# Transformer chain on one core: another order of columns, row squares and splits at two layer entries, and a gating norm placed inside the local attention

### What does this kernel compute?

```python
def even_mixer(x, ...):                     # first layer of the first block
    a_out = sliding_window_sink_attention(q, k, v, sinks)
    b_out = chunked_spatial_gating(gelu(bu), gelu(bv), sgu_ln_g, sgu_ln_b, sgu_w, sgu_b)
    return concatenate([a_out, b_out]) @ w_out

def chunked_spatial_gating(u, v, ln_g, ln_b, w_s, b_s):
    vg = layer_norm(v by 8 groups of 64, ln_g, ln_b)
    mixed = einsum('gts,bnsgc->bntgc', tril(w_s), vg) + b_s
    return u * mixed

def second_block(x, c, ctx, ...):
    for i in range(2):
        h = modulate(rmsnorm(x, norm1_g[i]), sh1, sc1)
        hc = modulate(rmsnorm(xc, norm1_g[i]), csh1, csc1)
        y, yc = (diff_attention, gqa_attention)[i](h, hc, ...)   # keys, values from context and latents
        x = x + g1 * y
        x = x + g2 * swiglu(modulate(rmsnorm(x, norm2_g[i]), sh2, sc2), ...)
        if i == 0:
            xc = xc + cg1 * yc
            xc = xc + cg2 * swiglu(modulate(rmsnorm(xc, norm2_g[i]), csh2, csc2), ...)
    return x
```

### What does the change do?

Three places change their order, with the weight loads reordered to suit, and some ScalarE square roots move. For the context path the columns of the latents and `columns(1)` go ahead of all eight head tiles, which are now one call. For the grouped layer the context's value tile goes first, then `to_at`, then the key tile, and the latents' value tile waits for one bank less. The gating norm becomes a function called from attention steps 1, 5, 9 and 13, with `PX` as scratch. Ahead of the norm after the experts and of the last feed-forward's row squares, ScalarE takes a dummy square root early and makes fewer or later splits before the real one.

```diff
# loads
+            cols256(gqa_in, D + 256)
             cols256(gqa_in, D)
-            cols256(gqa_in, D + 256)
             cols256(gqa_in, D + 256)
# TensorE
                 gemm(2, at=1)
-                heads_t(4, 0, 0, False, at=1)
+                columns(1)
                 to_at(HL, wait=False)
-                columns(1)
-                heads_t(0, 4, 0, False, at=1)
+                heads_t(4, 4, 0, False, at=1)
                 diff_attention(0)
...
-                heads_t(1, 0, 1, False, at=1, odd=1)
                 gemm(1, 256, at=1)
+                to_at(HL, wait=False)
+                heads_t(1, 0, 1, False, at=1, odd=0)
...
             context_and_latents()
-            to_at(HL)
+            pe.wait_ge(wb_freed, c.get("wb") - 1)
             gemm(1, 256)
             tables(1)
# ScalarE
-            def rms(rows=X):
+            def rms(rows=X, early=False):
+                if early:
+                    nc.scalar.activation(ms[:, 5:6], ms[:, 4:5], ACT.Sqrt)
                 for t in range(NT):
-                    stat()
+                    if early:
+                        c.add("stat")
+                        act.wait_ge(stat_ready, c.get("stat"))
+                    else:
+                        stat()
...
+                        if it in (1, 9):
+                            root(hs[:, 1, 0:8])
...
+                nc.scalar.activation(ms[:, 5:6], ms[:, 4:5], ACT.Sqrt)
                 assert c.get("tile") == c.get("split") == c.get("limit")
+                c.add("limit", 2)
+                c.add("y", 2)
+                root(mv[:, 0, 0:1])
                 c.n["limit"] = (MOE_AT[1], TOTAL)[layer]
-                c.add("y", 2)
-                norm()
+                root(mv[:, 1, 0:1])
...
-            tiles(4)
-            rms()
+            tiles(3)
+            c.add("tile")
+            rms(early=True)
# VectorE
-                heads_t(k_context, [], G_DK, 0, False)
+                columns(1)
                 to_at(a, b8)
-                columns(1)
-                heads_t([], own_q, G_DK, 0, False)
+                heads_t(k_context, own_q, G_DK, 0, False)
...
-                heads_t([KT[:, 0:2, 0:TOK]], [], G_GK, 1, False)
                 rms_to_h(asked=True)
                 y_to([V[:, t, 0:256] for t in range(NT)], 256, 1)
                 settled()
                 to_at(*state["last"])
+                heads_t([KT[:, 0:2, 0:TOK]], [], G_GK, 1, False)
...
+                    def gate_norm(it):
+                        if it not in (1, 5, 9, 13):
+                            return
+                        t = it // 8
+                        v = H[:, t, 1280:1792].rearrange("p (g c) -> p g c", g=8)
+                        sq = PX[:, 0, :].rearrange("p (g c) -> p g c", g=8)
+                        if it % 8 == 1:
+                            # mean, centred rows, squares, their sum; asks ScalarE for the root
...
+                            return
+                        done()
...
+                        # reciprocal, scale, gain and bias; releases the rows to TensorE
...
+                    attention(16, 1, lambda i: (i // 8 + 1) * P, "sink", 1.0, lambda i: i % 8 == 7, o_evac, gate_norm)
```

More of the change, by code:

```diff
@@ L1732, in context_and_latents @@
                               A["c_ax64"].rearrange("(t p) c -> p t c", p=P)).then_inc(tab_landed, 16)
+                tiles(2)
                 rms()
@@ L1735, in context_and_latents @@
                 c.add("y", 2)
-                tiles(4)
-                heads_t(4, 0, 0, False)
-                to_at(shifts(0, 0, 0))
+                tiles(2)
                 plain(1)
                 c.add("wb")
-                heads_t(0, 4, 0, False)
+                to_at(shifts(0, 0, 0))
+                heads_t(4, 4, 0, False)
                 diff_attention(0)
@@ L1776, in context_and_latents @@
                 rms()
-                heads_t(1, 0, 1, False, odd=1)
                 c.add("y", 1)
                 tiles(1)
+                to_at(shifts(0, 1, 0))
+                heads_t(1, 0, 1, False, odd=0)
             def norm():
@@ L1818, in _ @@
                     c.add("y", 2)
-                    for t in range(NT):
-                        root(hs[:, 1, 0:8])
                     plain(2)
@@ L1893, in _ @@
                           A["c_ax128"].rearrange("(t p) c -> p t c", p=P)).then_inc(tab_landed, 16)
-            to_at(shifts(0, 1, 0))
             c.add("y", 1)
@@ L2298, in gated, with attention @@
                     dve.wait_ge(tile_used, c.get("tile"))
-            def attention(n, s_groups, nk, kind, scale, o_at, o_evac):
+            def attention(n, s_groups, nk, kind, scale, o_at, o_evac, fill=None):
                 t0 = c.get("t")
@@ L2374, in attention @@
                         o_evac(it - 4)
+                    if fill is not None:
+                        fill(it)
                 c.add("t", n)
@@ L2758, in o_evac @@
                         o_split(at2_hi[:, 0:4, t * P:(t + 1) * P], at2_lo[:, 0:4, t * P:(t + 1) * P], 4, PS[:, 0, :])
[L2759 to L2764, removed]
-                        v = H[:, t, 1280:1792].rearrange("p (g c) -> p g c", g=8)
[L2766 to L2772, removed]
+                    def gate_norm(it):
+                        if it not in (1, 5, 9, 13):
+                            return
+                        t = it // 8
+                        v = H[:, t, 1280:1792].rearrange("p (g c) -> p g c", g=8)
+                        sq = PX[:, 0, :].rearrange("p (g c) -> p g c", g=8)
+                        if it % 8 == 1:
+                            if t == 0:
+                                done()
+                                done()
+                            D1(dve.tensor_reduce(hs[:, 0, 0:8], v, AXX, ALU.add))
+                            D1(dve.tensor_scalar(hs[:, 0, 0:8], hs[:, 0, 0:8], 1.0 / 64, None, ALU.mult))
+                            D1(dve.tensor_tensor(v, v, hs[:, 0, 0:8].unsqueeze(2).to_broadcast([P, 8, 64]), ALU.subtract))
+                            D1(dve.tensor_tensor(sq, v, v, ALU.mult))
+                            D1(dve.tensor_reduce(hs[:, 2, 0:8], sq, AXX, ALU.add))
+                            ask(dve.tensor_scalar(hs[:, 1, 0:8], hs[:, 2, 0:8], 1.0 / 64, LN_EPS, ALU.mult, ALU.add))
+                            return
@@ L2773, in _ @@
                         done()
+                        if t == 0:
+                            prm_wait()
                         D1(dve.reciprocal(hs[:, 2, 0:8], hs[:, 1, 0:8]))
@@ L2777, in _ @@
                         ready(dve.tensor_tensor(H[:, t, 1280:1792], H[:, t, 1280:1792], PRM[:, 0, 512:1024], ALU.add))
-                    dve.tensor_copy(mv[:, 0, 0:1], mv[:, 0, 1:2]).then_inc(prm_used, 1)
+                        if t == 1:
+                            dve.tensor_copy(mv[:, 0, 0:1], mv[:, 0, 1:2]).then_inc(prm_used, 1)
+                    attention(16, 1, lambda i: (i // 8 + 1) * P, "sink", 1.0, lambda i: i % 8 == 7, o_evac, gate_norm)
+                    c.add("tile", 4)
                     for t in range(NT):
```

### What does the profiler show before the change?

How to read it: one execution, slowest core, us unless ns; L and a number is a source line. 1 busy time by engine, 2 the same in 40 slices (tenths; PEclk the granted TensorE clock), 3 DMA queues, 4 the chain that set the end, 5 groups by cost and what they waited for, 6 DMA issues and landing times. The chain is left out here.

```text
span 2172.7 us, 29049 instructions
## 1 busy us (share of the span) xinstructions
PE 1951.6 (90%) x11525; PEld 1479.2 (68%) x11525; DVE 743.1 (34%) x1336; ACT 741.9 (34%) x1030; POOL 1010.0 (46%) x784
## 2 busy tenths in 40 slices
PE   6889888999789997999887998999999997887998
PEld 5556654555366764555476685789988997767997
DVE  3553232111433133111344766721163114533112
ACT  3332321001333222000244554544454444444442
POOL 6326500000346620000273384088888886516886
PEclk9979998999899998999997997999999999998999
DMA  7536668999756649999852253056565565304662
GB/s 261 193 126 204 247 246 350 421 421 421 281 202 244 224 169 403 421 421 421 341 169 98 71 174 95 1 162 187 188 178 174 178 192 170 116 16 130 189 182 94
DMA packets 267331, 477.01 MB, mean 220 GB/s; under 512 B 13690, under 2 KB 193900, under 8 KB 242508
## 3 DMA queue, kind: packets, MB, share of 16 engines
q1 hardware_dynamic: 261164, 459.81, 58.9%
q10 hardware_dynamic: 6048, 15.53, 2.0%
HBM read 474.15 MB, written 1.15 MB: 219 GB/s over the span
## 5 line engine op out<-in xcount | busy, mean ns | idle before, releaser
L654 POOL TENSOR_TENSOR w_lo<-raw,w_hi 128x512 fp32r<-128x512 f32 x780 | 1009.8, 1330 | 1146.3 <-ACT w_hi L1436 1146.3
L720 PE MATMUL PS<-at_hi,w_hi 128*128 128x256 f32 x1680 | 487.5, 290 | 20.9 <-DVE at_lo L1946 16.9
L1436 ACT ACTIVATE w_hi<-raw 128x2048 fp32r<-128x2048 f32 x195 | 371.6, 1908 | 342.4 <-PE PS L722 334.0
L721 PE MATMUL PS<-at_lo,w_hi 128*128 128x256 f32 x1680 | 480.5, 286 | 0.0
L722 PE MATMUL PS<-at_hi,w_lo 128*128 128x256 f32 x1680 | 480.2, 286 | 0.0
L720 PEld LDWEIGHTS PS<-at_hi,w_hi 128*128 128x128 f32 x1680 | 327.8, 195 | 36.2 <-DVE at_lo L1946 16.3
L721 PEld LDWEIGHTS PS<-at_lo,w_hi 128*128 128x128 f32 x1680 | 327.7, 195 | 3.7 <-issue 2.6
L722 PEld LDWEIGHTS PS<-at_hi,w_lo 128*128 128x128 f32 x1680 | 327.6, 195 | 0.0
L720 PE MATMUL PS<-w_hi,at_hi 128*128 128x512 f32 (+1 forms) x480 | 192.2, 400 | 32.1 <-DVE at_lo L1946 13.7
L721 PE MATMUL PS<-w_lo,at_hi 128*128 128x512 f32 (+1 forms) x480 | 187.7, 391 | 0.0
L722 PE MATMUL PS<-w_hi,at_lo 128*128 128x512 f32 (+1 forms) x480 | 187.4, 390 | 0.0
(11 more groups left out here) (318 smaller groups left out, 2489.2 us busy)
## 6 DMA issues: line engine op xcount, KB each, us to landing
raw<-ffn_w_gu SPq DMA_DIRECT2D x132, 512.0 KB, 5.0
raw<-ada_w SPq DMA_DIRECT2D x64, 768.0 KB, 5.6
raw<-ffn_w_down SPq DMA_DIRECT2D x66, 512.0 KB, 4.1
raw<-l_e_up SPq DMA_DIRECT2D x24, 1024.0 KB, 20.0
raw<-diff_w_in SPq DMA_DIRECT2D x48, 512.0 KB, 4.6
raw<-l_xkv SPq DMA_DIRECT2D x32, 512.0 KB, 5.5
w_plain_hi<-l_e_gate SPq DMA_DIRECT2D x16, 1024.0 KB, 16.0
w_plain_lo<-l_e_gate SPq DMA_DIRECT2D x16, 1024.0 KB, 18.2
```

Of the source, the lines that this page charges most:

```text
L654: ins = nc.gpsimd.tensor_tensor(w_lo[:, n % RING, part], raw[:, order_of(n) % RAW, part], w_hi[:, n % RING, part].bitcast(F32), ALU.subtract)
L720: pe.matmul(dst, s_hi, m_hi, start=first, stop=False)
L721: pe.matmul(dst, s_hi, m_lo, start=False, stop=False)
L1436: nc.scalar.activation(w_hi[:, n % RING, :], raw[:, s % RAW, :], ACT.Copy).then_inc(hi_done, 1)
```

### How long did it take before?

| what | value |
|---|---|
| time, median of 3 runs | 2177.96 us (2174.87 to 2184.02) |
| time of the profiled execution | 2174.45 us |
| its span | 2172.7 us |
| PE busy | 1951.6 us (90%) |
| POOL busy | 1010.0 us (46%) |
| DVE busy | 743.1 us (34%) |
| ACT busy | 741.9 us (34%) |
| mean granted TensorE clock | 0.947 of full |

### Faster or slower?

Run time went down by 1.6%.

| | before | after |
|---|---|---|
| time, median | 2176.89 us (4 runs, 2174.87 to 2184.02) | 2141.54 us (4 runs, 2134.72 to 2143.98) |
| time of the profiled execution | 2174.45 us | 2143.98 us |
| its span | 2172.7 us | 2142.2 us |
| PE busy | 1951.6 us | 1944.4 us |
| DVE busy | 743.1 us | 751.1 us |

The ratio is 0.9844, with a 95% interval from 0.9818 to 0.987: 34.0 us less (28.3 to 39.6), worked out on 2176.89. (The two medians differ by 35.4 us; the text goes by the ratio.) The forecast was 18.5 us less. The matrix work is the same in both, 11525 matmuls, and TensorE's busy time fell by only 7.2 us (its matmuls are the same, some now run at the higher clock); most of the gain is idle time.

A forecast was written before the change was run, and what follows sets the result against it. TensorE bounds the kernel but idles for VectorE's chain; filled idle was counted as context 7.5 plus about 1 for the clock, grouped 6, last feed-forward 1.5, norm 2.5: 18.5 us less, 2159.5 us (2147 to 2171).

The forecast's parts named there:

- the gating norm: 19 us from 146 us: VectorE busy 14.53 us, TensorE idle 5.9 us; moving that work into the attention counted as 2.5 us.
- The context's order: Context entry: latents' columns made before the key tiles, query tiles following the keys at once; net 7.5 us less.
- the clock: Context entry, where TensorE's clock was 0.62 in the 15 us from 1137 us: about 1 us gained.
- the old hole: Context entry, 15 us from 1137 us with TensorE busy 4.49 us: about 10.5 us of idle go.
- the new one: Smaller gap ahead of the context's first key tile, from value copies and then the first quarter: 3 us.
- The grouped entry: 30 us from 1820 us: key tile runs while columns are split, filling most of 11 us idle; 6 us counted.
- ScalarE's roots: Last feed-forward: 1.91 us split and 1.28 us table load around the row squares, 1.5 us; after the experts, about 0.
- The strongest way to the other side: Norm on the attention's chain, context's first gap as long as the removed one, GpSimd's splits late: time near 2190 us.

### Why was the prediction wrong?

The forecast was 2159.5 us (2147 to 2171), 18.5 us less; measured were 2141.54 us, 34.0 less. The direction was right, and so was the cause as far as the sum went (TensorE idle behind VectorE's chain, filled by a new order). One cause was not in the sum, weight splits that ScalarE held back, and one term was far too small, the gating norm.

**The main cause of the gain is the entry of the context path**, 14.6 of the 30.5 us by which the two traces differ, and it has two causes. With only its order changed (the latents' columns ahead of eight head tiles in one call) the kernel took 2164.61 us, ratio 0.9953, 10.2 us less: four waits of TensorE, 10.9 us in all between the last key tile and the first query tile, are gone. With only ScalarE's bookkeeping changed there (two value tiles counted as used, and so two more weights split, ahead of the rows' squares) it took 2167.61 us, ratio 0.9972, 6.1 us less.

**The term left out of the sum: the splits held back (measured 6.1 us, interval 3.0 to 8.9; forecast 0).** The forecast read the entry as one hole, from 1137 to 1152 us. The kernel before had another at 1100.7 us, 4.35 us long, and the matmuls behind it started 0.43 us apart instead of 0.23. It was in the waits as "POOL w_lo", and GpSimd seemed the cause. But GpSimd itself stood 5.46 us waiting for ScalarE, which stood 5.2 us doing nothing ahead of the squares, in program order behind them the splits that GpSimd needed. The line that mends it, `tiles(2)` ahead of `rms()`, was in the full change, and the forecast gave it no term. The earlier splits also move the rows' scaling later, by 2.6 us against the end of the experts, and no wait of TensorE came of it, since TensorE wants the rows only behind the last value tile.

**The context's order (forecast 7.5 and 1 for the clock, measured 10.2 alone, interval 4.6 to 15.9).** The forecast took it that making the latents' columns ahead of the key tiles fills TensorE's wait for VectorE. This mechanism was right, the old hole and the new one (3.1 to 3.2 us, forecast 3) as well. The clock is the uncertain part: in the whole change the stretch of the first key tile shows 0.65, with the order alone 1.00.

**The term that was far too small: the gating norm (forecast 2.5; moved alone 6.1, interval 2.2 to 10.2, and 7.4 in the trace of the place itself).** The forecast moved VectorE's norm from behind the local attention into it, and cut the prize for two reasons that the runs refute. It held that each attention step waits for VectorE: with the norm moved alone, VectorE does 10.2 us more in the attention's 65 us and the attention gets 0.2 us longer. It held that the loads of modulation weights bind later: these waits are 14.3 us, before 14.6. And it counted idle time alone: TensorE's idle time behind the attention fell by 3.3 us, but the stretch shrank by 7.4 us, since the same 58 matmuls were busy for 9.7 instead of 13.9 us, at a clock of 0.81 instead of 0.59. The forecast also took VectorE's whole busy time there, 14.5 us, for the norm; what moved was 10.2 us.

**The grouped entry (forecast 6, measured 5.7 alone, interval 2.4 to 8.9)** was right: with the key tile run while the columns are split, a wait of 8.63 us became 3.0.

**ScalarE's roots (forecast 1.5 at the last feed-forward and 0 behind the experts).** Changed alone, their ratio is 0.9988 (0.997 to 1.0006), not to be told from no change. At the last feed-forward the split of 1.91 us went from ahead of the row squares and the table load of 1.28 us from between them, as forecast, and TensorE got its rows 1.8 us earlier, but 0.9 us came back at the next step. Behind the second experts, forecast as 0, the table load now stands ahead of the first split, and TensorE reaches its next tile 7.1 us behind their last products, before 6.3.

The Trainium skill, "ScalarE: Activation LUTs", section "What ACT_TABLE_LOAD costs", puts a change of table set at about 1283 ns of load and 1380 ns of drain. The trace of the kernel before agrees with the load (1.28 us) and shows no such drain at this place: the load starts at 1963.44 us, 0.01 us behind the end of the instruction ahead, and the root starts at 1964.73 us, as soon as it ends. By the page's total, as an estimate, moving the load away would have been worth 2.66 us; the trace decides for 1.28.

**The strongest way to the other side (2190 us)** had three conditions: the norm lies on the attention's chain, the new hole at the context is as long as the old one, and GpSimd's split parts come too late. None came true: the attention got 0.2 us longer, the new hole is 3.1 us against 10.9, and GpSimd's split parts were in time for all eight head tiles (none of TensorE's waits there is for them).

The parts measured alone are 10.2, 6.1, 6.1, 5.7 and 2.6 us, 30.7 in all. Their ratios multiply to 0.9860, and the whole was 0.9844 (0.9818 to 0.987). No further cause is needed, though one of a few us could hide: the intervals of the five parts leave the product open by about 0.004 either way (an estimate, their half widths added as squares). Two things stay open. One is why the first key tile is at the low clock in the whole change and not with the order alone. The other is how much of the 3.3 us between 30.7 and 34.0 is chance: the kernel before had a median of 2176.89 us beside the changed kernel and 2173.5 us in the later comparisons, which is of the same size.

### What carries over to other kernels?

- When TensorE waits for an engine that itself waits for a third, read the third one's timeline: an engine that executes in program order and stands idle ahead of a step nobody needs yet holds back the work that everybody needs. Putting the feeding work ahead of that step cost one moved line and gave 6.1 us.
- A sequential block on VectorE can go into an attention loop almost for nothing: 10.2 us of it cost 0.2 us here, in the four steps in which VectorE had stood 3.8 to 7.1 us. Busy shares say that there is room, the idle time ahead of single steps says where. No run put the block into other steps, so that the choice of steps matters is argued and not shown.
- Size a hole by its idle time and by the clock of the matmuls behind it: behind the local attention 3.3 us of the 7.4 were idle time and 4.2 slower matmuls.

### What did the runs show of the hardware?

- Of 7.4 us won behind the local attention, with the gating norm moved alone, 3.3 were idle time; the rest is TensorE's clock, 0.59 before and 0.81 after, for the same 58 matmuls. A group of 16 matmuls of 64 columns took 2.94 and 3.68 us in the kernel before and 2.00 us each with the pauses gone.
- After two short waits of the same size (1.0 us, and 2.0 to 2.2 us) the same first key tile ran at a clock of 0.65 in two kernels and at 1.00 in a third. The third was the kernel with only the context's order changed, in which a wait of 4.45 us had stood ahead of the last value tile, 13 us earlier. So the clock behind a short wait was not settled by that wait alone. What settled it stays open.
- Table loads on ScalarE took 1.28 us each. Four of them more, inside the local attention, did not lengthen it by more than 0.2 us.
